# Stage seams of a two-layer decoder step: early normalisation of two tiles, a shared weight buffer, row stores by tile

## The diff under test

The row pairs left for the sums are divided over the first 30 groups. At the start of group 30 the last pairs are added and the two gathered tiles get their variances; during group 30 they are centred and scaled. After the last group only the three dense tiles are normed. One buffer, `held`, lives across peer 0, mlstm and peer 1: peer 0 loads the first two weight chunks of mlstm into it during its last groups, and mlstm loads the first query weights of peer 1. In a peer stage the query weights are loaded before the sub-keys. In peer 1 each tile of `y` is stored when it is normed; the store stage is gone, and its two small copies move into the mla stage.

```diff
+ROWS_END = (NGRP - 2) * KD
-    sums = NGRP * KD
-    return at | {("sum", m): (m + 1) * left // sums - m * left // sums for m in range(sums)}
+    return at | {("sum", m): (m + 1) * left // ROWS_END - m * left // ROWS_END if m < ROWS_END else 0 for m in range(NGRP * KD)}
...
+HELD = (KEPT * GI - KEPT_X) * TD
+RING_W = 2 * KD * 448
...
-        held = sb("held", [P, (KEPT * GI - KEPT_X) * TD])
-        wq = held[:, 0:2 * GI * D].rearrange("p (a k n) -> p a k n", a=2, k=KD)
+        wq = held[:, HELD - 2 * GI * D:HELD].rearrange("p (a k n) -> p a k n", a=2, k=KD)
+        next_w = held[:, 0:RING_W].rearrange("p (a k n) -> p a k n", a=2, k=KD)
+        first_wq = 0 if w_next is not None else 1
...
-        gain, shift = held[:, 0:D], held[:, D:2 * D]
+        gain = held[:, RING_W:RING_W + D]
...
-                sp.dma_start(kT[:, 0, :], k1T_dram).then_inc(k_in, 16)
-                sp.dma_start(kT[:, 1, :], k2T_dram).then_inc(k_in, 16)
...
-                for i in range(2):
+                for i in range(first_wq, 2):
                     load_wq(i)
+                sp.dma_start(kT[:, 0, :], k1T_dram).then_inc(k_in, 16)
+                sp.dma_start(kT[:, 1, :], k2T_dram).then_inc(k_in, 16)
...
                     load_w(g)
                     load_v(g)
+                if w_next is not None:
+                    wn = w_next.rearrange("(k p) n -> p k n", p=P)
+                    for i, (a, m) in enumerate(O_CHUNKS[0:2]):
+                        sp.dma_start(next_w[:, i, :, 0:m], wn[:, :, a:a + m]).then_inc(next_in, 16)
+                    sp.wait_ge(next_in, 32)
+                if y_out is not None:
+                    for t in range(TILES):
+                        sp.wait_ge(normed, t + 1)
+                        sp.dma_start(y_out[t * P:(t + 1) * P, :], x[:, t, :]).then_inc(y_sent, 16)
+                    sp.wait_ge(y_sent, 16 * TILES)
...
+                def variances(tiles):
+                    for t in tiles:
+                        if t in DTS:
+                            dve.wait_ge(rows_t, t - DTS[0] + 1)
+                        for i in range(2):
+                            ins = V.bn_stats(stats[:, t, i, :], rows_of(t)[:, i * 512:(i + 1) * 512])
...
+                def centre(t):
+                    dve.wait_ge(norm_in, 32)
+                    stt(out=x[:, t, :], in0=rows_of(t), scalar=mv[:, 0, t, 0:1], in1=gain, op0=ALU.subtract, op1=ALU.mult).then_inc(centred, 1)
+
+                def scale(t):
+                    dve.wait_ge(centred, t + 1)
+                    stt(out=x[:, t, :], in0=x[:, t, :], scalar=mv[:, 3, t, 0:1], in1=shift, op0=ALU.mult, op1=ALU.add).then_inc(normed, 1)
...
                         take_rows(("sum", m))
-                for n in range(len(PICKS) - LAG, len(PICKS)):
-                    add_row(n)
...
+                        if m == ROWS_END:
+                            for n in range(len(PICKS) - LAG, len(PICKS)):
+                                add_row(n)
+                            dve.wait_ge(row_used, len(PICKS))
+                            variances(GTS)
+                        if m == ROWS_END + 4:
+                            deviations(0)
+                        if m in (ROWS_END + 5, ROWS_END + 6):
+                            centre(m - ROWS_END - 5)
+                            scale(m - ROWS_END - 5)
+                variances(DTS)
+                centre(DTS[0])
+                deviations(1)
+                for t in DTS:
+                    if t < SAMP:
+                        centre(t + 1)
+                    scale(t)
...
-def mlstm_layer(nc, base, A, x, O):
+def mlstm_layer(nc, base, A, x, O, ring):
...
-                load_w(0)
-                load_w(1)
...
                 sp.dma_start(Ss, A["cn_s"]).then_inc(ss_in, 16)
+                sp.dma_start(ring[:, HELD - GI * D:HELD].rearrange("p (k n) -> p k n", k=KD), A["wq1"].rearrange("(k p) n -> p k n", p=P)[:, :, 0:512]).then_inc(wq_in, 16)
...
-        peer(nc, 0, B, A, x)
-        mlstm_layer(nc, B, A, x, O)
-        peer(nc, 1, B, A, x)
-        store(nc, [(O["y"].rearrange("(t p) d -> p t d", p=P), x[:, :, :]),
-                   (O["shift"][0:1, :], A["x0"][SEQ - 1:SEQ, :]),
-                   (O["shift"][1:1 + NB, :], A["x0"][SEQ:, :].rearrange("(b s) d -> b s d", s=SEG)[:, NS, :])])
+        with nc.sbuf_tensor("held", [P, HELD], F32) as held:
+            peer(nc, 0, B, A, x, held, None)
+            mlstm_layer(nc, B, A, x, O, held)
+            peer(nc, 1, B, A, x, held, O["y"])
```

More of the change, by code:

```diff
@@ L1262, in _ @@
                 sp.dma_start(O["kpe"].rearrange("(t p) c -> p t c", p=P), kr[:, :, :]).then_inc(stores, 16)
-                sp.wait_ge(stores, 32)
+                sp.dma_start(O["shift"][0:1, :], A["x0"][SEQ - 1:SEQ, :]).then_inc(stores, 16)
+                sp.dma_start(O["shift"][1:1 + NB, :], A["x0"][SEQ:, :].rearrange("(b s) d -> b s d", s=SEG)[:, NS, :]).then_inc(stores, 16)
+                sp.wait_ge(stores, 64)
             @block.gpsimd
@@ L1899, with peer @@
 BANK_USED = [max([j for j in range(i) if UNIT_BANKS[j] == UNIT_BANKS[i]], default=-1) for i in range(UNITS)]
-def peer(nc, layer, C, A, x):
+HELD = (KEPT * GI - KEPT_X) * TD
+RING_W = 2 * KD * 448
+def peer(nc, layer, C, A, x, held, y_out):
     n = str(layer)
@@ L1906, in peer, with peer_mix @@
         peer_mix(nc, "peer" + n, C, x, A["wq" + n], A["k1T" + n], A["k2T" + n], A["uT" + n], A["v" + n], A["u_rows" + n], A["v_rows" + n],
-                 A["early"], A["grids"], region, y, A["ln2_g" + n], A["ln2_b" + n])
-def peer_mix(nc, name, C, x, wq_dram, k1T_dram, k2T_dram, uT_dram, v_dram, u_rows, v_rows, hidden_dram, grids, region, y, gain_dram, shift_dram):
+                 A["early"], A["grids"], region, y, A["ln2_g" + n], A["ln2_b" + n], held, None if layer else A["w_in_o"], y_out)
+def peer_mix(nc, name, C, x, wq_dram, k1T_dram, k2T_dram, uT_dram, v_dram, u_rows, v_rows, hidden_dram, grids, region, y, gain_dram, shift_dram, held, w_next, y_out):
     NQ = 2 * PH
@@ L1942, in peer_mix @@
         v_late = part([GI, D])
-        gates_late, w_late, pad = part([NBLK, 2 * GI * BLK]), part([GI, TD]), part([KD, P])
+        gates_late, w_late, pad, shift = part([NBLK, 2 * GI * BLK]), part([GI, TD]), part([KD, P]), part([D])
         xT = sb("xT", [P, KD, TD])
@@ L1988, in peer_mix @@
         variance, root, centred, normed = sem("variances"), sem("deviations"), sem("rows_centred"), sem("rows_normed")
-        y_first = sem("residual_taken")
+        y_first, next_in, y_sent = sem("residual_taken"), sem("next_weights_loaded"), sem("rows_stored")
         TURNS = list(GTS) + list(DTS)
@@ L2014, in load_wq @@
                         sp.wait_ge(q_ok, 4 * (i - 1))
-                    sp.dma_start(wq[:, i % 2, :, :], wv[:, :, i % 4 * 512:(i % 4 + 1) * 512]).then_inc(w_in[i % 2], 16)
-                for i in range(2):
+                    sp.dma_start(wq[:, 1 - i % 2, :, :], wv[:, :, i % 4 * 512:(i % 4 + 1) * 512]).then_inc(w_in[i % 2], 16)
+                for i in range(first_wq, 2):
                     load_wq(i)
+                sp.dma_start(kT[:, 0, :], k1T_dram).then_inc(k_in, 16)
+                sp.dma_start(kT[:, 1, :], k2T_dram).then_inc(k_in, 16)
                 for h in range(URING):
@@ L2118, in queries @@
                     i = c // 4
-                    pe.wait_ge(w_in[i % 2], 16 * (i // 2 + 1))
+                    if i >= first_wq:
+                        pe.wait_ge(w_in[i % 2], 16 * len(range(i, first_wq - 1, -2)))
                     if c >= 2:
@@ L2123, in queries @@
                     for k in range(KD):
-                        mm = mmul(bank[:, c % 2, 0:m], wq[:, i % 2, k, c % 4 * P:(c % 4 + 1) * P], cols[:, k, :], start=k == 0, stop=k == KD - 1)
+                        mm = mmul(bank[:, c % 2, 0:m], wq[:, 1 - i % 2, k, c % 4 * P:(c % 4 + 1) * P], cols[:, k, :], start=k == 0, stop=k == KD - 1)
                     mm.then_inc(q_ok, 1)
@@ L2141, in _ @@
                     turns(n)
-                pe.wait_ge(k_in, 32)
                 for i in range(2):
@@ L2145, in _ @@
                 queries(0, xg)
+                pe.wait_ge(k_in, 32)
                 for c in range(1, NQ):
@@ L2368, in _ @@
                     gelu_rows(("sum", m))
-                act.wait_ge(variance, 1)
-                a_(mv[:, 1, :, 0], mv[:, 0, :, 1], ACT.Sqrt).then_inc(root, 1)
+                for i, at in enumerate((slice(0, len(GTS)), slice(len(GTS), TILES))):
+                    act.wait_ge(variance, i + 1)
+                    a_(mv[:, 1, at, 0], mv[:, 0, at, 1], ACT.Sqrt).then_inc(root, 1)
             @block.vector
@@ L2510, in weigh, with deviations @@
                         tt(w3, w3, gates[pair % 2][:, :, at:at + BLK], ALU.mult).then_inc(weighed, 1)
+                rows_of = lambda t: y[:, t, :] if t in GTS else bank[:, ROW_BANKS[t - DTS[0]]:ROW_BANKS[t - DTS[0]] + 2, :].rearrange("p a b -> p (a b)")
+                def variances(tiles):
[4 more added lines that the diff above has]
```

(24 more changed lines are left out.)

## The computation

```python
def layer_norm(x, g, b):
    return (x - x.mean(-1)) * rsqrt(x.var(-1) + 1e-5) * g + b

def peer(x, wq, k1, k2, u_tab, v_tab):          # 8 heads, 16 experts each, of 16384
    q = x @ wq
    idx, gate = best_16_pairs(q, k1, k2)        # softmaxed gates
    act = gelu(einsum('bd,bhkd->bhk', x, u_tab[idx])) * gate
    return einsum('bhk,bhkd->bd', act, v_tab[idx])

# layer 0: RWKV-7 and latent attention, then peer; layer 1: mLSTM, then peer
# after every sub-layer: x = layer_norm(ALPHA * x + f(x))
```

## Where the time went without the edit

| | before |
|---|---|
| time, median of 3 | 4237.89 us (4236.56 to 4241.05) |
| profiled execution | 4231.82 us, span 4230.1 us |
| TensorE busy | 3700.6 us, 87% |
| VectorE busy | 2486.9 us, 59% |
| GpSimd busy | 1506.8 us, 36% |
| ScalarE busy | 991.9 us, 23% |
| DMA | 1154.18 MB, mean 273 GB/s |
| gathers (queue 0) | 570.80 MB, 35.3% of the DMA engines' span |

### Its profile

The page is one execution under the profiler, slowest core; times in us unless marked ns, Lnnn a source line. Parts: engine busy times, 40 slices in busy tenths (PEclk is TensorE's granted clock), DMA queues, the critical chain, the costliest instruction groups (busy, mean ns, idle before and its releaser), DMA issues. The chain is left out here.

```text
span 4230.1 us, 49863 instructions
## 1 busy us (share of the span) xinstructions
PE 3700.6 (87%) x17208; PEld 2783.0 (66%) x17208; DVE 2486.9 (59%) x5436; ACT 991.9 (23%) x2782; POOL 1506.8 (36%) x1332
## 2 busy tenths in 40 slices
PE   9788957677899989889999689958999899899996
PEld 4477844445777767777777445536777677677775
DVE  0155542332598898874555513354897988745556
ACT  0132201122122255430000112211222455410000
POOL 0021213332033566565555200000344656654542
PEclk9898977888999989989999899978999899899998
DMA  3100057786488999999999575414698999999996
GB/s 133 44 14 18 28 162 192 212 227 191 164 315 296 354 398 417 416 396 372 392 400 406 218 264 178 151 52 146 262 343 317 401 416 416 408 380 383 388 406 236
DMA packets 366292, 1154.18 MB, mean 273 GB/s; under 512 B 33602, under 2 KB 157140, under 8 KB 338075
## 3 DMA queue, kind: packets, MB, share of 16 engines
q0 software_dynamic: 159920, 570.80, 35.3%
q1 hardware_dynamic: 180330, 511.00, 33.0%
q10 hardware_dynamic: 25792, 69.21, 4.3%
HBM read 1084.85 MB, written 61.52 MB: 271 GB/s over the span
## 5 line engine op out<-in xcount | busy, mean ns | idle before, releaser
L2079 POOL DMA_INDIRECT peer_ru<-in_u_rows,peer_expert x512 | 777.0, 1518 | 1644.2 <-DVE peer_dot L2395 812.4
L2162 PE MATMUL peer_bank<-peer_xT,peer_u 128*128 128x288 f32 x4096 | 1036.7, 411 | 0.0
L2162 PEld LDWEIGHTS peer_bank<-peer_xT,peer_u 128*128 128x128 f32 x4096 | 778.8, 193 | 207.7 <-issue 0.8
L2395 DVE CUSTOM_DVE_ANT_0 peer_ru<-peer_ru,x 128x1024 f32<-128x1024 f32 x512 | 625.3, 1222 | 468.5 <-PE peer_bank L2217 426.5
L2385 DVE SCALAR_TENSOR_TENSOR y<-peer_rv,peer_weight,y 128x1024 f32<-128x1024 f32 x512 | 657.7, 1285 | 88.5 <-issue 50.3
L2087 POOL DMA_INDIRECT peer_rv<-in_v_rows,peer_expert x512 | 518.8, 1013 | 223.8 <-issue 146.0
L2217 PE MATMUL peer_bank<-peer_u 128*128 128x288 f32 x1408 | 354.3, 414 | 27.5 <-DMA peer_u<-in_v 27.5
L2239 ACT ACTIVATE peer_act_g<-peer_dot 128x1 f32<-128x1 f32 x512 | 103.3, 202 | 1150.9 <-DVE peer_dot L2395 1142.6
L2217 PE MATMUL peer_bank<-region 128*128 128x288 f32 x1408 | 345.0, 406 | 0.0
L2217 PEld LDWEIGHTS peer_bank<-peer_u 128*128 128x128 f32 x1408 | 271.8, 194 | 108.2 <-DMA peer_u<-in_v 32.5
L2217 PEld LDWEIGHTS peer_bank<-region 128*128 128x128 f32 x1408 | 267.5, 190 | 73.9
(11 more groups left out here) (528 smaller groups left out, 4744.6 us busy)
## 6 DMA issues: line engine op xcount, KB each, us to landing
peer_u<-in_uT SPq DMA_DIRECT2D x128, 1024.0 KB, 8.6
peer_u<-in_v SPq DMA_DIRECT2D x32, 2048.0 KB, 13.0
region<-in_v SPq DMA_DIRECT2D x32, 2048.0 KB, 12.2
mlstm_w_in<-in_w_in_o SPq DMA_DIRECT2D x30, 1792.0 KB, 7.3
mla_vals<-in_cache_ckv POOLq DMA_DIRECT2D x256, 128.0 KB, 5.7
peer_held<-in_wq SPq DMA_DIRECT2D x16, 2048.0 KB, 8.8
mla_keys<-in_keysT SPq DMA_DIRECT2D x176, 144.0 KB, 5.2
scratch_early<-peer_hidden ACTq DMA_DIRECT2D x44, 576.0 KB, 9.7
```

What stands on the lines that cost most here:

```text
L2079: pool.indirect_dma_start(ru[:, n % U_ROWS, :], None, u_rows, bass.IndirectOffsetOnAxis(ap=expert[:, T, k:k + 1], axis=0)).then_inc(ru_in[ ...
L2162: mm = mmul(bank[:, UNIT_BANKS[i], 0:TD], u[:, h % URING, i % 2, k, :], xT[:, k, :], start=k == 0, stop=k == KD - 1)
L2395: V.tensor_tensor_reduce(r, r, x[:, T, :], 1.0, 0.0, ALU.mult, ALU.add, dot[:, n:n + 1]).then_inc(dot_ok, 1)
```

## A guess before measuring

Bounds: TensorE's products with full DMA engines in the sums, VectorE alone after the last product, weight waits at seams. Removing 23.4, 4.5, 11 and 1 us (40) less 16 us for gathers nets 24 us: 4214 us, between 4197 and 4230.

## On the chip

The edit saved 0.65% of the run time.

| | before | after |
|---|---|---|
| time, median of 8 | 4243.12 us (4236.56 to 4250.06) | 4214.08 us (4204.46 to 4228.39) |
| profiled execution | 4231.82 us, span 4230.1 us | 4216.59 us, span 4214.6 us |
| TensorE busy | 3700.6 us, 87% | 3725.1 us, 88% |
| DMA | 1154.18 MB, 273 GB/s | 1154.19 MB, 274 GB/s |
| wait of L2217 / L2235 for `v`, products reading `peer_u` | 27.5 us | 36.9 us |

The ratio is 0.9935, 95% interval 0.9918 to 0.9952: 27.6 us of the median of before (20 to 35 us).

A forecast was written before the change was run, and what follows sets the result against it.

The forecast's parts named there:

- Two tiles normed early shorten each tail by 11.7 us: After the last product of each expert layer: last scaling ends 11.7 us earlier, 23.4 us over two layers.
- The stores by tile save 4.5 us: At the kernel's end: the store overlaps the last norming, saving 4.5 of the 10.5 us remaining of the span.
- The weights loaded ahead remove waits of 5.48 and 5.69 us: At the next layer and the second expert layer: TensorE's waits for weights both go, 11 us.
- The fear that the gain would get lost in the recurrent layer: Part of the slower case: seam savings do not carry through the recurrent layer; about 4250 us, chance of slower 0.04.
- The first expert layer gains 1 us from its loads' new order: At the first expert layer: an allowance of 1 us removed.
- The crowded gathers cost 8 us a layer: In the sums: 100 row pairs in 30 groups, not 32; 11 us a layer, charged as 8, 16 us in all.
- The charge counts bytes alone: In the 20 late groups of the sums: 4.4 MB more at 391 GB/s, 11 us a layer, charged as 8.
- Late rows could hold up the last group's weighing: Slower case in the sums: early groups absorb no gathers, late rows delay weighing; some 20 us a layer, chance 0.04.

## Looking back

### Why the prediction was right

The main cause: the change takes waiting out of the ends of both expert layers (30.0 us, 11.8 and 18.2) and out of two seams (12.3 us), and gives 22.8 us back in the sums, because 100 row pairs a layer (1.05 MB each) now go in 30 groups instead of 32 through DMA engines that were already full (a share of 1.00 before in the stretch from 3835 us). With the early norm left out the kernel took 4224.67 us and with the early norm alone 4233.15 us, beside 4241.35 us of before in those runs; with six of the 256 pairs of each layer left out it took 4184.40 us, beside 4216.88 us of the whole change. Measured: a ratio of 0.9935 (0.9918 to 0.9952), from 4243.12 to 4214.08 us; forecast 4214 us.

The mechanism was forecast; the hit to 0.1 us is luck. 40 us were to be removed and 16 us paid back, a net of 24; the two traces show 42.3 and 22.8, a net of 19.5. The medians differ by 29.0 us and the ratio is worth 27.6 us, so some 8 us of the measured gain are not to be found in the stages of the two traces; the interval of the ratio, 20 to 35 us, leaves open whether they are more than scatter. The forecast started from 4237.89 us, the median of three runs, where that of eight is 4243.12 us, and these 5 us happened to make up for it. Point by point:

- *Two tiles normed early shorten each tail by 11.7 us.* Held. In the trace the first expert layer's tail, from the last product to the next layer's first instruction, fell from 26.57 to 14.81 us, 11.8 us. With this part alone it was 14.8 us too.
- *The stores by tile save 4.5 us.* A little too small: in the kernel with the seams and the stores changed but the norm as before, the end behind the last product fell from 35.9 to 29.3 us, 6.6 us. In the whole change the second tail and the stores together gave 18.2 us, not 16.2.
- *The weights loaded ahead remove waits of 5.48 and 5.69 us.* Held. TensorE's first products wait 0.95 and 0.77 us for the copies of the transposed rows instead, the recurrent layer is 6.1 us shorter and the second expert layer up to its sums 6.2 us. That is more than the waits saved (4.53 and 4.92 us); 0.8 us of the first are products that run faster behind the shorter wait. The fear that the gain would get lost in the recurrent layer fell: it is there also in the kernel with only the seams (466.8 us against 473.3).
- *The first expert layer gains 1 us from its loads' new order.* From its first transposes (1069.71 us before, 1079.83 after) to its first product (1078.97 and 1088.44) it takes 9.26 and 8.61 us: 0.65 us, within what can't be told apart here.
- *The crowded gathers cost 8 us a layer.* The mechanism was right, the size of this term was not: 7.7 and 15.1 us in the trace, 6.8 and 17.7 us in a second trace of the same kernel, 7.4 and 7.5 us with the early norm alone. With 6 of the 256 pairs left out, so that each of the 30 groups gathers as much as one of 32 did, the sums took 516.8 and 511.9 us, below the 518.0 and 517.9 us of before, though two tiles are still normed inside them. The charge was 11 us by bytes for the 20 late groups, less what the last two groups give back. The place was right: up to group 10 the whole change loses 0.0 to 3.0 us a layer, in the groups 11 to 29 it loses 13.9 to 16.7 us, more than the bytes gave. The last two groups come out 1.3 to 7.3 us shorter, but the first layer's are 7.3 us shorter also in the kernel that still gathers in them, so it is not shown that this is time given back by the moved gathers.
- *The charge counts bytes alone.* In the sums two things cost time: TensorE's waits for `v`, and groups of products, behind a wait or at the start of the sums, that ran at a lower granted clock. How they share the cost changes from one execution to the next. In the first layer the waits rose by 0.9 us (14.20 to 15.11) and the slow groups (those over 15.79 us) by 6.8 us (5.9 to 12.7); in the second trace of the same kernel the waits rose by 5.0 us and the slow groups by 1.5 us. In the second layer it was 8.5 us of waits (13.30 to 21.82) and 7.0 us of slow groups (6.5 to 13.5), then 10.5 and 7.4 us.
- *Late rows could hold up the last group's weighing.* They didn't: while group 30 of the second layer ran, VectorE was busy for 12.98 of 16.00 us, and in both layers the last group started without a wait.

The DMA share of the change is one that the Trainium skill tells of: by "DMA: Bandwidth & Descriptors", section "Issuing engines are not separate DMA queues", transfers that different engines start run on the same 16 DMA engines and interleave. The runs agree: the gathers that GpSimd issues lengthen the waits for the loads that SyncE issues: they are 9.57 us in the second layer's sums with six pairs less and 21.82 us with all.

Not settled: why the second layer's sums pay more with the whole change, in both traces, when both layers pay alike (7.4 and 7.5 us) with the early norm alone. In the groups 11 to 29 the two layers are nearer to each other (13.9 and 16.7 us, then 14.0 and 16.1); the rest of the difference lies in the first group and in the last two. Every stage is known from one or two traces, and stages of kernels that should not differ there scatter by several us. The kernel without six pairs was timed in 4 runs, one of them at 4207.61 us, so its gain has the widest interval.

### What to carry to other kernels

Work taken out of a stretch where one engine runs alone was worth its whole duration here, and a load moved ahead of a seam at least the wait that it saved; both could be read off the timeline beforehand to within a microsecond (11.7 us forecast and 11.8 measured for a tail, 5.5 and 5.7 against 6.1 and 6.2 for the seams), the overlapped store to about two (4.5 and 6.6). Before squeezing a background stream into a shorter stretch to free its end, look at the DMA share of that stretch: where it was 1.00 already, two thirds of what the shorter tails gave were paid back when done alone. Price such a payback by the bytes over the rate that the full DMA engines move, without a discount, and expect about that much or more: here the bytes gave 11 us a layer for the late groups, and they lost 10 to 17 us. And keep the net beside the noise: stages of single traces scatter by several us, so a sum that meets the median to a fraction of a microsecond has met it by luck.

### What the runs showed of the hardware

A wait inside a dense stretch can cost more than its own length. TensorE's granted clock around the wait of 4.56 us that ended at 2299.09 us, in peer 0's sums of the kernel after (us, busy us, granted clock, DMA share, GB/s):

```profile
core 0: us, PE busy (x) PEld busy (x), PEclk, DMA share, GB/s
2291.00:2294.00 3.00, 3.00 (x14) 2.37 (x13) 1.00 0.98 407
2294.00:2299.00 5.00, 0.53 (x3) 0.07 (x1) 0.90 1.02 409
2299.00:2302.00 3.00, 2.91 (x6) 2.19 (x7) 0.50 1.05 427
2302.00:2305.00 3.00, 3.00 (x8) 2.10 (x7) 0.53 1.01 423
2305.00:2308.00 3.00, 3.00 (x14) 2.37 (x13) 1.00 0.99 400
```

After the wait the clock is granted at 0.50 and 0.53, about the lower of its two levels (1.2 of 2.4 GHz), in two stretches of 3 us, in which 14 products start, as many as in the one stretch of 3 us behind them; the group takes 18.61 us instead of 15.68. The Trainium skill tells of the same in "TensorE: Matmul & The Clock Gate", section "HAM oscillation — how this bites in real kernels": a wait for a DMA can throttle TensorE again, so that the next tile starts cold. The trace agrees, and adds that it isn't certain: waits of nearly the same length were followed by a group of 15.79 us (2.67 us, with six pairs less) or of 18.78 us (2.88 us, in the kernel after).
